# Modulation in four quarters, key tiles contracted four rows of weights at a time, tokens first in the weights' queue

**Profile.** How to read it: one execution, slowest core, us unless ns; L and a number is a source line. 1 busy time by engine, 2 the same in 40 slices (tenths; PEclk the granted TensorE clock), 3 DMA queues, 4 the chain that set the end, 5 groups by cost and what they waited for, 6 DMA issues and landing times.

```text
span 900.8 us, 15155 instructions; the slowest of 8 cores (887.2 to 900.8 us)
## 1 busy us (share of the span) xinstructions
PE 782.6 (87%) x5453; PEld 528.8 (59%) x5453; DVE 409.6 (45%) x944; ACT 255.7 (28%) x416; POOL 57.6 (6%) x64
## 2 busy tenths in 40 slices
PE   1475899787989999999988999999999996999764
PEld 0032466454648667777766777677777783677210
DVE  1205115134766768888534344345456557332001
ACT  2226115226766621221213222212322211111100
POOL 1000010202111200000000000000000012400000
PEclk9997999999999989999999999999999997999886
DMA  9999999999797879989997797999999998999995
GB/s 271 338 335 339 314 322 333 280 333 329 245 320 224 267 269 338 288 300 317 306 314 252 271 323 269 308 337 326 325 334 342 311 360 282 336 343 341 316 342 217
DMA packets 39208, 277.41 MB, mean 308 GB/s; under 512 B 4752, under 2 KB 5088, under 8 KB 5856
## 3 DMA queue, kind: packets, MB, share of 16 engines
q1 hardware_dynamic: 37152, 268.71, 88.6%
q10 hardware_dynamic: 720, 4.21, 1.6%
q0 software_dynamic: 1264, 3.53, 1.3%
HBM read 276.17 MB, written 0.26 MB: 307 GB/s over the span
## 4 chain that ended last, share of the span: by engine, by line
PE 54%; DMA 33%; DVE 3%; ACT 3%; issue 2%; ACTq 1%; DVEq 1%; SPq 1%; POOL 0%; POOLq 0%
DMA raw<-weights 29%; PE bank L680 11%; PE bank L852 11%; PE bank L854 10%; PE bank L855 10%; DMA raw_late<-weights 4%; PE bank L657 2%; PE bank L705 2%; PE bank L700 2%; PE bank L701 1%; PE bank L715 1%; ACT w_hi L986 1%; DVE w_lo L1247 1%; PE bank L724 1%; SPq L561 1%
## 5 line engine op out<-in xcount | busy, mean ns | idle before, releaser
L852 PE MATMUL bank<-h_hi,w_hi 128*128 128x512 f32 (+1 forms) x640 | 244.2, 382 | 12.3 <-DVE w_lo L1247 12.3
L854 PE MATMUL bank<-h_lo,w_hi 128*128 128x512 f32 (+1 forms) x640 | 239.2, 374 | 0.0
L855 PE MATMUL bank<-h_hi,w_lo 128*128 128x512 f32 (+1 forms) x640 | 238.7, 373 | 0.0
L1247 DVE TENSOR_TENSOR w_lo<-raw,w_hi 128x1024 fp32r<-128x1024 f32 x76 | 91.3, 1223 | 184.6 <-ACT w_hi L986 184.4
L986 ACT ACTIVATE w_hi<-raw 128x1024 fp32r<-128x1024 f32 x76 | 78.7, 1055 | 291.4 <-DMA raw<-weights 262.2
L852 PEld LDWEIGHTS bank<-h_hi,w_hi 128*128 128x128 f32 x640 | 123.2, 192 | 39.1 <-issue 24.3
L855 PEld LDWEIGHTS bank<-h_hi,w_lo 128*128 128x128 f32 x640 | 122.6, 192 | 16.3
L854 PEld LDWEIGHTS bank<-h_lo,w_hi 128*128 128x128 f32 x640 | 122.8, 192 | 14.8
L680 PE MATMUL bank<-raw,small 128*32 128x512 f32 x256 | 44.2, 786 | 49.3 <-DMA raw<-weights 39.4
L680 PE MATMUL bank<-raw,h_own 128*32 128x512 f32 x616 | 73.3, 597 | 6.8 <-DMA raw<-weights 6.8
L680 PEld LDWEIGHTS bank<-raw,small 128*32 128x32 f32 x256 | 6.8, 121 | 74.9 <-issue 74.9
(11 more groups left out here) (259 smaller groups left out, 894.2 us busy)
## 6 DMA issues: line engine op xcount, KB each, us to landing
raw<-weights SPq DMA_DIRECT2D x211, 1024.0 KB, 11.6
b_state<-weights SPq DMA_DIRECT2D x21, 1024.0 KB, 13.0
raw_late<-weights SPq DMA_DIRECT2D x18, 1024.0 KB, 14.8
a_state<-weights SPq DMA_DIRECT2D x6, 1024.0 KB, 13.3
xs<-tokens ACTq DMA_DIRECT2D x4, 1024.0 KB, 23.9
e_state<-rows POOLq DMA_DIRECT2D x5, 256.0 KB, 9.0
e_state<-level_masks_b POOLq DMA_DIRECT2D x1, 448.0 KB, 9.0
b_state<-decay_weights POOLq DMA_DIRECT2D x6, 64.0 KB, 7.9
```

Of the source, the lines that this page charges most:

```text
L852: pe.matmul(dst, hi, h_hi[:, kt, first_slot:SLOTS], start=n < 2 * B_TILES and i == 0 or kt == 0, stop=False)
L854: pe.matmul(dst, hi, h_lo[:, kt, first_slot:SLOTS], start=False, stop=False)
L855: mm = pe.matmul(dst, lo, h_hi[:, kt, first_slot:SLOTS], start=False, stop=n < 2 * B_TILES and i == KT // 2 - 1 or kt == KT - 1)
L1247: dve.tensor_tensor(w_lo[half][:, :], raw[slot][:, half * (UNIT // 2):(half + 1) * (UNIT // 2)], w_hi[half][:, :].bitcast(F32), ALU.subtra ...
```

**Old kernel.**

- time, median of 3 runs: 905.62 us (901.7 to 918.51)
- time of the profiled execution: 902.79 us
- its span, slowest core: 900.8 us
- PE busy: 782.6 us (87%)
- DVE busy, ACT busy: 409.6 us, 255.7 us
- DMA moved: 277.41 MB, mean 308 GB/s
- the weights' queue: 268.71 MB, 88.6% of 16 engines' span
- chain that ended last: PE 54%, DMA 33%, DVE 3%, ACT 3%

**Task.**

```python
def layer(x, c, ctx, c_ctx, w_ada, b_ada, norm_g, w_in, ...):      # D_MODEL 2048, 256 latent + 256 context tokens
    shift, scale, gate = split(silu(c) @ w_ada + b_ada, 3)          # the modulation: 2048 x 6144
    shift_c, scale_c, _ = split(silu(c_ctx) @ w_ada + b_ada, 3)
    h_ctx = rms_norm(ctx, norm_g) * (1 + scale_c) + shift_c
    h_x = rms_norm(x, norm_g) * (1 + scale) + shift
    # a_q a_i a_ff a_fb a_g (first mixer), b_q b_k b_v b_rf b_rb b_g (second), m_a m_b
    cols = h @ w_in                                                 # for both token sets
    o_a = bidirectional gated scan of 16 heads; o_b = the same of 4 heads, other order of tokens,
          with a decay from the low-rank b_rf, b_rb
    y = sigmoid(m_a) * (norm_gate(o_a) @ w_pa) + sigmoid(m_b) * (norm_gate(o_b) @ w_pb)
    return rms_norm(x + gate * (y @ w_out))
```

**Modification.**

- `mod0`, `mod1` (16 units each) become `mod0` to `mod3` (8 units each, a unit holding two rows of 1024 columns). Each quarter's modulation gives a quarter of the hidden state.
- The eight key tiles are contracted in four parts of four rows each. Three of the four parts run among the modulation's units and the first two units of `bq`, the last in steps 0 to 7. The partial sums are kept in `k_part`: ScalarE copies the first, VectorE adds the next ones.
- Step 0 starts after two of the eight units of `bq`; the others and what follows are spread otherwise over the steps (`units_in`).
- The tokens go first in the queue that carries the weights, instead of in ScalarE's queue beside them. The turning of the tokens starts at unit 1 instead of 8, four tiles a unit instead of two.
- The modulation's matmuls take 256 columns instead of 512, twice as many.

```diff
-GROUPS = (("mod0", 16), ("mod1", 16), ("bq", 8), ("aq", 16), ...
+GROUPS = (("mod0", 8), ("mod1", 8), ("mod2", 8), ("mod3", 8), ("bq", 8), ("aq", 16), ...
-M_HEAD = FIRST_UNIT["aq"]
+QUARTERS = 4
+MOD_UNITS = KT // 2
+M_HEAD = FIRST_UNIT["bq"] + 2
 def units_in(k):
-    return 4 if G_STEP <= k < G_STEP + G_STEPS else 3
+    if k == 2 or G_STEP <= k < G_STEP + G_STEPS:
+        return 4
+    if k == B_TILES - 1:
+        return 2
+    return 4 if k % 2 and B_TILES < k < G_STEP - 1 else 3
-HALVES_AT = [KT + i for i in (4, 7, 10, 12, 14, 16, 18, 19)]
-KEYS_COME = [KT + i for i in (1, 7, 11, 16)]
+HALVES_AT = [MOD_UNITS * (q + 1) + i for q in range(QUARTERS - 1) for i in (2, 4, 6, 9)]
+KEYS_COME = [MOD_UNITS * (q + 1) + i for q in range(QUARTERS - 1) for i in (0, 4)] + [MOD_UNITS * QUARTERS]
...
         def _(sp):
+            for t in range(TILES):
+                sp.dma_start(xs[:, t, :], x_d[t]).then_inc(x_here[t], 16)
...
+            def key_quarter(p):
+                q, m = divmod(p, B_TILES)
+                n, j = divmod(p, 2)
+                dst = ps_k[j][:, :]
+                if j == 0:
+                    pe.wait_ge(lo_done, n + 1)
+                if p < 2:
+                    pe.wait_ge(xT_read, KT)
+                elif p < B_TILES + 2:
+                    pe.wait_ge(part_done, p - 1)
+                elif p < 3 * B_TILES + 2:
+                    pe.wait_ge(sum_done, p - B_TILES - 1)
+                else:
+                    pe.wait_ge(bk_read, p - 3 * B_TILES - 1)
+                for i in range(KT // QUARTERS):
+                    kt = q * (KT // QUARTERS) + i
+                    if m == 0:
                         pe.wait_ge(h_done, kt + 1)
+                    at = slice((j * (KT // QUARTERS) + i) * P, (j * (KT // QUARTERS) + i + 1) * P)
+                    hi, lo = w_hi[n % 2][:, at], w_lo[n % 2][:, at]
+                    pe.matmul(dst, hi, h_hi[:, kt, :], start=i == 0, stop=False)
+                    pe.matmul(dst, hi, h_lo[:, kt, :], start=False, stop=False)
+                    mm = pe.matmul(dst, lo, h_hi[:, kt, :], start=False, stop=i == KT // QUARTERS - 1)
+                mm.then_inc(part_used, 1)
...
-            XT_AT = 8
-            for u in range(HALVES_AT[-1] + 1):
+            XT_AT = 1
+            for u in range(M_HEAD):
                 if u in HALVES_AT:
                     n = HALVES_AT.index(u)
-                    if n >= 2:
-                        pe.wait_ge(part_done, n - 1)
-                    else:
-                        pe.wait_ge(xT_read, KT)
-                    key_half(n, ps_k[n % 2][:, :], 0)
-                    if n == 0:
-                        rank_half(0)
+                    for p in (2 * n, 2 * n + 1):
+                        key_quarter(p)
+                    if n % 4 == 0:
+                        rank_quarter(n // 4)
                 group_unit(u)
...
         def _(act):
             act.dma_start(cc, cc_d).then_inc(c_here, 16)
-            for t in range(TILES):
-                act.dma_start(xs[:, t, :], x_d[t]).then_inc(x_here[t], 16)
...
+            def keys_sum(p):
+                m = p % B_TILES
+                dve.wait_ge(part_used, p + 1)
+                if p < 2 * B_TILES:
+                    dve.wait_ge(part_done, m + 1)
+                dve.tensor_tensor(k_part[m], ps_k[m % 2][:, :], k_part[m], ALU.add).then_inc(sum_done, 1)
```

More of the change, by code:

```diff
@@ L62 @@
 NB = B_TILES * HALF
-GROUPS = (("mod0", 16), ("mod1", 16), ("bq", 8), ("aq", 16), ("bg", 16), ("gate", 16), ("mb", 16), ("ag", 16),
+GROUPS = (("mod0", 8), ("mod1", 8), ("mod2", 8), ("mod3", 8), ("bq", 8), ("aq", 16), ("bg", 16), ("gate", 16), ("mb", 16), ("ag", 16),
           ("ma", 16), ("bv", 16), ("pb", 16), ("ai", 16), ("pa", 16), ("out", 16))
-M_BANK = dict(zip([name for name, _ in GROUPS], (0, 1, 0, 1, 0, 1, 0, 1, 0, 1, 1, 0, 1, 0)))
+M_BANK = dict(zip([name for name, _ in GROUPS], (0, 1, 0, 1, 0, 1, 0, 1, 0, 1, 0, 1, 1, 0, 1, 0)))
 M_BEFORE = {name: [M_BANK[n] for n, _ in GROUPS[:i]].count(M_BANK[name]) for i, (name, _) in enumerate(GROUPS)}
@@ L113 @@
     USED_UP.append((None, ("M", _i)))
-STREAM.append(("K", KEY_HALVES))
 for _k in range(K_STEPS):
-    if _k < B_TILES and _k % 2:
-        STREAM.append(("K", KEY_HALVES + (_k + 1) // 2))
+    if _k == 1:
+        STREAM.append(("K", B_TILES - 1))
+    elif _k == B_TILES - 1:
+        STREAM.append(("K", B_TILES))
     elif _k > B_TILES:
         STREAM.append(("K", _k))
-    if _k < B_TILES and _k % 2 == 0:
-        USED_UP.append((None, ("K", KEY_HALVES + _k // 2)))
+    if _k in (0, 4):
+        USED_UP.append((None, ("K", B_TILES - 2 + _k // 4)))
     elif _k >= B_TILES:
@@ L136 @@
 STREAM += [("M", i) for i in REST_UNITS]
-PARTS_EARLY = sum(u < 2 * KT for u in HALVES_AT)
 AT = {what: n for n, what in enumerate(STREAM)}
@@ L181, in splits @@
     if k <= B_TILES:
-        return [B_TILES + 1 + k] if k else []
+        return [13 + k // 2] if k and k % 2 == 0 else []
     return [2 * k, 2 * k + 1] if k < K_STEPS else []
@@ L195, in side_steps @@
     if k == 0:
-        todo += [("bqT",), ("rankT",)]
+        todo.append(("rankT",))
+    if k == end_step("bq") + 1:
+        todo.append(("bqT",))
     if k == 1:
@@ L229 @@
              [("ga", kt) for kt in range(KT + 1)] + [("oaT",), ("yT",), ("fold",)]
-ALL_STEPS = [[("modT", 0), ("modT", 1)]] + [side_steps(k) for k in range(K_STEPS)] + [LAST_STEPS]
+ALL_STEPS = [[("modT", q) for q in range(QUARTERS)]] + [side_steps(k) for k in range(K_STEPS)] + [LAST_STEPS]
 SHARED = {"pm": slice(0, SEQ), "outT": slice(SEQ, SEQ + P), "out": slice(SEQ + P, SEQ + 2 * P)}
@@ L398, in build_program @@
         first = ExitStack()
+        sb("before_xT", [P, B_TILES * SLOTS], F32, first)
         xT = sb("xT", [P, KT, SLOTS], F32, first)
@@ L523, in queries_here, with weights_used @@
             eng.wait_ge(m_read[M_BANK[name]], M_BEFORE[name] + 1)
+        def weights_used(eng, n):
+            if n < 2 * B_TILES:
+                eng.wait_ge(part_used, 2 * n + 2)
+            else:
+                eng.wait_ge(half_used, n + 1 - 2 * B_TILES)
         def low_of(eng, t):
@@ L589, in _ @@
             pool.dma_start(fold, fold_d).then_inc(fold_here, 16)
-            own_hidden(1)
+            own_hidden(2)
+            own_hidden(3)
             pool.wait_ge(h_done, KT)
-            pool.wait_ge(rank_done, 2)
+            pool.wait_ge(rank_done, QUARTERS)
             pool.drain()
@@ L647, in group_unit @@
                     elif name != "ai":
-                        pe.wait_ge(own_done, 2)
-                elif name == "bq" and kt == KT // 4:
-                    pe.wait_ge(own_done, 2)
+                        pe.wait_ge(own_done, QUARTERS)
+                elif name == "bq" and kt % 2 == 0:
+                    pe.wait_ge(own_done, kt // 2 + 1)
                 w = arrived(pe, ("M", u))
@@ L730, in side @@
                 if kind in ("bqT", "aqT", "obT", "oaT", "yT"):
-                    turn_quarters(step, {"bqT": 3, "aqT": 4, "obT": 5, "oaT": 6, "yT": 7}[kind], 2 if kind == "bqT" else 4)
+                    turn_quarters(step, {"bqT": 5, "aqT": 6, "obT": 7, "oaT": 8, "yT": 9}[kind], 2 if kind == "bqT" else 4)
                 elif kind == "rankT":
@@ L842, in side, with key_half @@
                     pe.matmul(bank[:, 0:1], fold, z_rstd, start=True, stop=True).then_inc(done_of(step), 1)
-            def key_half(n, dst, half, first_slot=0):
+            def key_half(n, dst, half, first_slot):
                 pe.wait_ge(lo_done, n + 1)
@@ L857, in key_half @@
-                mm.then_inc(half_used, 1)
-            def rank_half(part):
+                    hi, lo = w_hi[n % 2][:, i * P:(i + 1) * P], w_lo[n % 2][:, i * P:(i + 1) * P]
+                    pe.matmul(dst, hi, h_hi[:, kt, first_slot:SLOTS], start=kt == 0, stop=False)
+                    pe.matmul(dst, hi, h_lo[:, kt, first_slot:SLOTS], start=False, stop=False)
+                    mm = pe.matmul(dst, lo, h_hi[:, kt, first_slot:SLOTS], start=False, stop=kt == KT - 1)
+                mm.then_inc(half_used, 1)
@@ L862, in rank_half, with rank_quarter @@
+            def rank_quarter(q):
                 pe.wait_ge(wr_here, 16)
-                pe.wait_ge(h_hi_done, (part + 1) * KT // 2)
-                for kt in range(part * KT // 2, (part + 1) * KT // 2):
-                    j = kt % 4
+                pe.wait_ge(h_hi_done, (q + 1) * KT // QUARTERS)
+                for j in range(KT // QUARTERS):
+                    kt = q * (KT // QUARTERS) + j
                     mm = pe.matmul(ps["a"][j * 2 * RANK:(j + 1) * 2 * RANK, :], wr_raw[:, kt * 2 * RANK:(kt + 1) * 2 * RANK],
-                                   xT[:, kt, :], start=kt < 4, stop=kt >= KT - 4)
+                                   xT[:, kt, :], start=q == 0, stop=q == QUARTERS - 1)
@@ L881, in _ @@
                 group_unit(u)
-                for kt in range(2 * (u - XT_AT), 2 * (u - XT_AT) + 2):
```

(120 more changed lines are left out.)

56 lines of the change are left out of this document (23 added, 33 removed).

**Estimate beforehand.** Weights were taken to bound the kernel ahead of the steps; TensorE 32 us ahead, less 8 us in steps 0 to 7 and 5 us for deferred units and waits, left about 19 us: 885 us, 80% range 870 to 903.

**Outcome.** The kernel now needs 3.4% more time.

The changed kernel is slower: median 934.04 us (931.43 to 938.42) against 905.27 us for the kernel before, ratio 1.034 with a 95% interval of 1.028 to 1.040. The profiled execution took 932.32 us; its slowest core spans 930.8 us, against 900.8 us before.

The account below looks back on a forecast made before the run.

Parts of the forecast that it names:

- 22 less 8: Steps 0 to 7: 22 us of matmuls done earlier, less 8 us taken back by weights and the second mixer's chain.
- Four halves of keys done early put TensorE 22 us ahead: Before step 0: four more key halves done, worth 22 us; with other terms TensorE is 32 us ahead.
- Step 0 near 153 us: Start of step 0: 153 us instead of 169.4, from units, key quarters, rank matmuls and slow starts.
- the sum for 51 us: First key quarter: starts near 51 us, after 16 MB of tokens, nine units and two key tiles at about 3.2 us each.
- a floor of 144 us: Start of step 0: the DMA bound for its 45 MB is 144 us.
- Deferred units and waits take 5 us: After the head: deferred units and waits for weights take another 5 us of the gain.
- The slack of 13% in the transfers: Between 300 and 400 us: the transfers have only 13% of slack, given with the 5 us for deferred units and waits.
- The rival named as strongest, 906 us: No real slack in later transfers, step 0 near 162 us, new sums delay splits: about 906 us; within 2% had 0.42.
- The sums on VectorE hide: Additional sums of key parts on VectorE: hidden in its idle time, no cost charged.
- The later stages move as a whole: Later stages: a chain of slots that moves along as a whole, so about 19 us of gain remain to the end.

**Why the prediction was wrong.**

The prediction was 885 us and a gain; the measured kernel takes 934.0 us, 3.4% more than before. The main cause of the outcome: the change alters the order of the weights' stream in a ring of five slots, so that transfers stand still where they ran before (the DMA share fell from 0.99 to 0.87 between 50 us and step 0, from 0.90 to 0.77 in steps 0 to 8, and from 0.89 to 0.83 in steps 9 to 19), and what it moves forward, matmuls, was not what bound the steps they left. Three edits of the order alone (the six units of weights that the change had moved into steps 9 to 19 put into steps 0 to 7, one key tile split a step later, each quarter's first key tile queued behind the unit after which TensorE turns the modulation) bring the changed kernel from 1.034 to 1.002 of before, with quarters and early keys untouched. The largest of them is the six late units: put late in the kernel before, alone, they cost 2.5% (1.6 to 3.4); put back in the changed one, alone, they bring it from 1.034 to 1.020. All eight cores show it: steps 9 to 19 take 153.7 to 159.6 us before and 172.5 to 183.2 us after, 154.4 to 156.5 with the units back, and 171.2 to 185.3 with the units late in the kernel before.

By stages, the prediction's sum had step 0 16 us earlier, steps 0 to 8 14 us shorter (22 less 8) and then 11 us for the six units and waits, together 19 us gained. Measured, step 0 came 8.7 us later, steps 0 to 8 were 3.0 us shorter, steps 9 to 19 24.6 us longer and the rest 0.3 us shorter, together 30 us lost. All three terms came out worse than forecast.

Point by point:

- *Four halves of keys done early put TensorE 22 us ahead.* This is the step that failed. With half of the key matmuls of steps 0 to 7 left out altogether, 22 us, the kernel before became 0.3% faster. Those steps are bound by the transfers (28 tiles at about 3.15 us, which is 1.05 MB at 333 GB/s, are 88 of their 102 us) and by the second mixer's chain. Up to step 8 the kernel before takes in 77 MB, tokens and weights, and so does the changed one with its six units put back: by an estimate 243 us at 3.15 us a MB, whatever the order of the matmuls, where the kernel before gets to step 8 in 272 us. The idle TensorE of the first 50 us was no reserve. The prediction did name both bounds for steps 0 to 7, but charged 8 us for them.
- *Step 0 near 153 us.* It came at 178.1 us. The first key quarter came at 61.0 us instead of 51, because the turning (transposing) of a quarter's modulation waits for the next quarter's first unit, which is queued behind a key tile and starts at 52.9 us, and about 6 us of turning, modulation and splits follow; the sum for 51 us had no term for these. (Its 16 MB is also one more than the tokens, nine units and two key tiles that it names, 15 MB.) This comes back for each quarter, and while TensorE stands the five slots are full: the DMA share from 50 us to step 0 fell from 0.99 to 0.87, some 17 us of idle transfers instead of one. With each quarter's first key tile queued behind that unit, step 0 came 11.4 us earlier, at 162.2 instead of 173.6 us, the two on one chip. The prediction took the transfers as a floor of 144 us and never asked whether the slots let them run.
- *Deferred units and waits take 5 us*, beside 6 us for the work of the six units. The steps that took them in grew by 24.6 us, about 4.1 us for each unit: 9.9 us of more busy time of TensorE, which was busy 96% of the time there already, and 14.7 us of waits. A key tile with four units fills the five slots. The four units then end in one burst, and the key tile of the step after next is the fourth thing asked for in it, where with three units it is the third. It comes 13 to 15 us later, and from step 13 on TensorE waits 3.4 to 4.7 us in every second step. The slack of 13% in the transfers was real (their share even fell to 0.83) but could not be used, because it lies in the time when all slots are full. The Trainium skill (Perfetto Trace Analysis, Identifying Performance Opportunities) says that the same gap repeating on the engine that should be saturated can mean too few buffers for the next tile; the trace agrees in so far as it shows such a gap: four waits for a split key tile, 15.9 us together, in every second step from 13 to 19, where the order before had 4.2 us in all these steps.
- *The rival named as strongest, 906 us.* It had step 0 late by the four chains and no use for the slack, both of which came true, but it ended at no change: it charged nothing for transfers that stop.
- *The sums on VectorE hide.* Right in the main: TensorE waits 4.5 us for them up to 300 us, and 3.0 us still with the order mended, when the whole kernel is at 1.002. *The later stages move as a whole.* Right: from step 20 to the end 455.4 us before and 455.1 us after.

What stays open: a sixth slot wasn't tried. The changed kernel wasn't run on the chips of the single edits, so its 1.034 comes from another pair. That the late units cost this much is shown by putting them late in the kernel before and early in the changed one; that the waits come from the number of slots, and not from another trait of that order, rests on the chain of waits. The split a step later shortened its steps by 7 us in the trace but was not told apart in the time, and how tokens first in the queue would do alone wasn't tried.

**What to carry to other kernels.**

Before moving matmuls out of a stage, ask what ends its last wait: leaving them out for one run costs little and tells about how much moving them can bring in the order that stands (here 0.3%). In a ring that is filled in order, count the tiles between one slow consumer and the next; if they fill the ring, the tile that the slow consumer needs next lands behind all of them, and a free share of the DMA engines says nothing. And units put into a stage in which TensorE is busy already cost their own time there (here about 5.4 us for six) besides the waits. When a dependent chain is made finer, look at what stands in the queue ahead of the tile that starts each link.

**What the runs showed of the hardware that was not expected.**

Fewer matmuls ran at a lower clock. With 22 us of key matmuls left out of the kernel before between steps 0 and 9, TensorE's busy time there fell by 14.6 us only (104.6 to 89.9 us), while the granted clock of the stretch went from 0.96 to 0.88; in the changed kernel it was 0.84. The two traces are of different chips. In steps 13, 15 and 19 of the changed kernel, after waits of 4.2, 3.6 and 4.7 us, the key matmuls start 0.43 us apart, the lower level (512 columns at 1.2 GHz), and go on 0.23 us apart, near the upper one: the key block of step 13 took 13.9 us, where before, after a wait of 1.4 us, the same block took 11.1. In step 17, after a wait of 3.4 us, the clock stayed at the upper level and the block took 11.2 us. The three slow starts agree with the Trainium skill (TensorE: Matmul & The Clock Gate, Part 1), by which the throttled level is the default and activity releases it. Three of the four waits thus cost more than their own length.
